# Hybrid mixer and branch layers: later order of blocks, and work by token halves

### What does this kernel compute?

```python
# hybrid mixer (layer 0 of the first block)
def conv_ssd_mixer(u, w_in, ...):
    proj = u @ w_in
    conv_in, z, xbc, dt_raw = jnp.split(proj, [s0, s1, s2], axis=-1)
    ya = conformer_conv(conv_in, ...)      # gate, 31-tap conv, layer norm over channels, silu
    yb = mamba2_ssd(z, xbc, dt_raw, ...)   # 4-tap conv, SSD scan, y * silu(z), rms_norm over channels
    return jnp.concatenate([ya, yb], axis=-1) @ w_out
...
# end of the first block, start of the second
h = h + 0.5 * rms_norm(swiglu(rms_norm(h, g[4]), ffn_w1[i, 1], ffn_w2[i, 1]), g[5])
h = layer_norm_2(x, ln_in_g, ln_in_b)
for layer in range(DEPTH):                 # the branch layers, DEPTH = 2
    proj = jnp.einsum('bsd,dc->bsc', h, w_in[layer])
    (rq, rk, rv, rg, hq, hf, hi, hg, sq, sk, sv, ga, gb, gc) = jnp.split(proj, split_points, axis=-1)
    ...
    h = layer_norm_2(DN_ALPHA * h + mix, ln_mix_g[layer], ln_mix_b[layer])
    ff = swiglu_2(h, ...) if layer % 2 == 0 else moe_swiglu(h, ...)
    h = layer_norm_2(DN_ALPHA * h + ff, ln_ffn_g[layer], ln_ffn_b[layer])
```

### What does the change do?

In the mixer the third xbc block (B and C of the scan) is made after the second gate and value blocks, and its convolution comes after the first taps of the other branch. The quarters of the z blocks are interleaved so that z of token half 0 is complete first. Gating, the norm's root, scaling, turning and the output rows of y go by token halves; the channel sums of the other branch stand between the chunks of the second half's rows. Centring and squaring go in two parts.

At the join of the two model blocks, each token half goes through the last rms norm and then at once through the layer norm; the layer norm's gain and bias are loaded a stage earlier (the gain into a free part of u). In both branch layers the first value block is made first, token half 0 and then half 1, each as soon as its half of h is turned and split; rq and rk follow. The splits of h's half 0 stand inside the norm's work on half 1 (`between`).

```diff
 # mixer, TensorE
-            for i in range(3):
+            for i in range(2):
                 pe_cols_fm(u, ("A", "xbc", i))
             for name, i, _ in KEYS_A[2:]:
                 pe_cols_fm(u, ("A", name, i))
+            pe_cols_fm(u, ("A", "xbc", 2))
...
-            z_quarters(0, 2, 3)
+            z_quarters(1, 0, 1)
             diagonal(0)
             rows(1)
-            z_quarters(1, 0, 1)
+            z_quarters(0, 2, 3)
...
             z_quarters(1, 2, 3)
             diagonal(1)
-            pe.wait_ge(sem("normed"), at("normed", ("A", "y", 1)))
-            pe_to_fm(y, KC, ("A", "y"))
-            claim(0, 1, 2, 3)
-            for k in range(KC):
...
+            turn_y(0)
+            rows_y(0, *range(KC))
+            turn_y(1)
+            rows_y(1, 0, 1, 2, 3)
+            pe.wait_ge(sem("conv_tap"), at("conv_tap", ("A half 1", TAPS - 1, 7)))
+            sums(4, hc, ("A", "sum"))
+            rows_y(1, 4, 5)
+            pe.wait_ge(sem("squared"), at("squared", ("A", 1)))
+            sums(5, sq_c, ("A", "sumsq"))
+            rows_y(1, 6, 7)
             pe_block_rows(yah, yal, KC, "mixA", ("A", "ya"), start=False)
 # mixer, ScalarE
-            z_out(0)
+            z_out(0, 0)
+            z_out(1, 0)
+            norm_y(0)
             exponents(1)
-            act_feed(4)
-            z_out(1)
+            z_out(0, 1)
+            z_out(1, 1)
             act_root_table()
...
+            turned_y(0)
+            act_feed(2)
+            norm_y(1)
+            act_feed(2)
+            turned_y(1)
 # mixer, VectorE
-            evicted(dve, "xbc_in", ("A", "xbc", 2))
-            dve_conv("ssm_tap", "A", xc, xp, 12, SCONV, "ssm_conv_w", None, range(12))
+            evicted(dve, "xbc_in", ("A", "xbc", 1))
+            dve_conv("ssm_tap", ("A", "x"), xc, xp, 12, SCONV, "ssm_conv_w", None, range(8))
...
-            taps(0, 5)
+            taps(0, 7)
+            evicted(dve, "xbc_in", ("A", "xbc", 2))
+            dve_conv("ssm_tap", "A", xc, xp, 12, SCONV, "ssm_conv_w", None, range(8, 12))
+            taps(7, 9)
...
-            taps(7, 11)
+            taps(10, 13)
             diagonal(0)
-            taps(11, 13)
+            gated(0)
             differences(1)
-            taps(13, 15)
+            taps(13, 14)
+            scaled(0)
             weighted(1)
...
-            taps(15, 19)
-            gated(0)
+            taps(14, 18)
             diagonal(1)
             gated(1)
-            taps(19, 21)
-            dve_recip(("A", "y"), rsd[:, 0:2], rot[:, 0:2])
...
-            taps(21, TAPS)
+            taps(18, 20)
+            scaled(1)
+            taps(20, TAPS)
 # norms
             for t in range(NT):
+                if key == "ln_in":
+                    dve_postnorm("ffn11", 0.5, "ln_in", (t,))
                 statistics(t)
+                if t and between is not None:
+                    between()
...
+                if key == "ffn11":
+                    pool_rows("ln_in", prev, a["ln_in_g_2"], a["ln_in_b_2"], first_gain)
                 pool_rows(key, prev, a["norm_g"][layer, g + 1])
...
-            pool_rows("ln_in", prev, a["ln_in_g_2"], a["ln_in_b_2"])
 # branch layers, TensorE
+        def pe_first_block_tm(key, h_key):
+            banks = next_pair(key)
+            halves = []
+            for t in range(NT):
+                if t == 0:
+                    pe_turn_h(h_key, (0, 1))
+                claim(banks[t])
+                cut = slice(t * P, (t + 1) * P)
+                for p in range(4):
+                    if t == 0:
+                        halves.append(pe_piece())
+                    high, low = halves[p]
+                    pe.wait_ge(sem("fm_split"), at("fm_split", (h_key, 2 * t + p // 2)))
+                    for k in (2 * p, 2 * p + 1):
+                        cols_of = slice((k % 2) * COLS, (k % 2 + 1) * COLS)
+                        m = products(bank(banks[t]), uh[:, k, cut], ul[:, k, cut], high[:, cols_of], low[:, cols_of],
+                                     first=(k == 0), last=(k == KC - 1))
...
+                    if t == 0 and p == 2:
+                        pe_turn_h(h_key, (2, 3))
+                    if t:
+                        piece_done(m)
...
-            pe_block_fm((l, "rq"), fm_key=("h", l), halves=True)
+            pe_first_block_tm((l, "rv", 0), ("h", l))
+            pe_block_fm((l, "rq"))
             pe_block_fm((l, "rk"))
-            for name in ("rv", "rg"):
-                for i in range(2):
-                    pe_block_tm((l, name, i))
+            pe_block_tm((l, "rv", 1))
+            for i in range(2):
+                pe_block_tm((l, "rg", i))
```

More of the change, by code:

```diff
@@ L658, in dve_prenorm, with act_postnorm_sums, act_postnorm_root @@
                     .then_inc(sem("normed"), mark("normed", (key, t)))
+        def act_postnorm_sums(key, t):
+            for half in range(2):
+                i = 2 * t + half
+                full_wait(act, 3 if key == "mixA" else i, key)
+                m = act.activation(junk[:, t, half * 512:(half + 1) * 512], acc[:, i, :], ACT.Square,
+                                   scale=D ** -0.5, accum_out=ssq[:, 4 + i:5 + i])
+                m.then_inc(sem("sumsq"), mark("sumsq", (key, i)))
+        def act_postnorm_root(key, t):
+            act.wait_ge(sem("sumsq"), at("sumsq", (key, 2 * t + 1)))
+            act.wait_ge(sem("first_sum"), at("first_sum", (key, t)))
+            act_root((key, t), rot[:, 2 + t:3 + t], ssq[:, 5 + 2 * t:6 + 2 * t], ssq[:, 2 + t:3 + t])
         def act_postnorm(key):
@@ L663, in act_postnorm, with dve_postnorm @@
             for t in range(NT):
[L664 to L676, removed]
+                act_postnorm_sums(key, t)
+                if key != "ffn11":
+                    act_postnorm_root(key, t)
+                elif t == 0:
+                    return
+        def dve_postnorm(key, factor, next_key, part=range(NT)):
+            if 0 in part:
+                dve.wait_ge(sem("rows_landed"), at("rows_landed", key))
+            for t in part:
                 for half in range(2):
@@ L689, in dve_postnorm, with dve_layernorm @@
                 dve.wait_ge(sem("acc_scaled"), scaled)
-                part = h_part(next_key, t) if next_key != "ln_in" or t else ("ln_in", "first")
+                h_key = h_part(next_key, t) if next_key != "ln_in" or t else ("ln_in", "first")
                 dve.scalar_tensor_tensor(out=h[:, t, :], in0=hn[:, t, :], scalar=rsd[:, 4 + t:5 + t], in1=h[:, t, :],
-                                         op0=ALU.mult, op1=ALU.add).then_inc(sem("h_ready"), mark("h_ready", part))
-        def dve_layernorm(key, with_acc, next_key):
+                                         op0=ALU.mult, op1=ALU.add).then_inc(sem("h_ready"), mark("h_ready", h_key))
+                if next_key == "ln_in":
+                    dve.wait_ge(sem("h_ready"), latest("h_ready"))
+        def dve_layernorm(key, with_acc, next_key, between=None):
             if with_acc == "experts":
@@ L733, in dve_layernorm @@
             for t in range(NT):
+                if key == "ln_in":
+                    dve_postnorm("ffn11", 0.5, "ln_in", (t,))
                 statistics(t)
+                if t and between is not None:
+                    between()
                 V(dve.scalar_tensor_tensor(out=h[:, t, :], in0=x[:, t, :], scalar=mv[:, 2 * t:2 * t + 1],
-                                           in1=rows[:, 0, :], op0=ALU.subtract, op1=ALU.mult))
+                                           in1=first_gain if key == "ln_in" else rows[:, 0, :], op0=ALU.subtract, op1=ALU.mult))
                 dve_recip((key, t), rsd[:, t:t + 1], rot[:, t:t + 1])
@@ L740, in dve_layernorm, with act_layernorm, pool_rows @@
                    .then_inc(sem("h_ready"), mark("h_ready", h_part(next_key, t)))
-        def act_layernorm(key):
-            act_root_table()
+        def act_layernorm(key, between=None):
+            if key != "ln_in":
+                act_root_table()
             for t in range(NT):
+                if key == "ln_in":
+                    act_postnorm_root("ffn11", t)
+                    if t == 0:
+                        act_postnorm_sums("ffn11", 1)
                 act.wait_ge(sem("variance"), at("variance", (key, t)))
                 act_root((key, t), rot[:, t:t + 1], mv[:, 2 * t + 1:2 * t + 2], eps5)
-        def pool_rows(key, previous, gain, bias=None):
+                if t == 0 and between is not None:
+                    between()
+        first_gain = u[:, 4:8, :].rearrange("p a b -> p (a b)")
+        def pool_rows(key, previous, gain, bias=None, place=None):
             if previous is not None:
                 pool.wait_ge(sem("h_ready"), at("h_ready", previous))
-            pool.dma_start(rows[:, 0, :], gain.partition_broadcast(P))\
+            pool.dma_start(rows[:, 0, :] if place is None else place, gain.partition_broadcast(P))\
```

(163 more changed lines are left out.)

22 lines of the change are left out of this document (10 added, 12 removed).

### What does the profiler show before the change?

One profiled execution on the slowest core, in us unless ns is written; L12 is line 12 of the kernel. 1 busy time (PEld: TensorE's weight loads), 2 busy tenths in 40 slices (PEclk: granted clock), 3 DMA queues, 4 the chain that ended last, 5 costly groups with the idle time before them and its releaser, 6 DMA issues.

```text
span 3369.2 us, 41757 instructions
## 1 busy us (share of the span) xinstructions
PE 3183.4 (94%) x15980; PEld 2669.2 (79%) x15980; DVE 2258.7 (67%) x2674; ACT 1868.8 (55%) x2452; POOL 14.4 (0%) x26
## 2 busy tenths in 40 slices
PE   6999889999999979999899899997999999999998
PEld 5888468788887867888688788886888888788886
DVE  4549855555545564656554647655898898898998
ACT  4442254544555435645444447463777777777775
POOL 0000000000000000000000000000000000000000
PEclk9999999999999989999899999997999999999999
DMA  8444255555435444534455344334999999999995
GB/s 271 163 154 150 75 182 187 181 187 174 132 101 194 137 169 166 178 125 150 163 193 179 128 152 174 125 125 162 345 357 354 342 357 354 339 360 353 356 356 186
DMA packets 381165, 719.10 MB, mean 213 GB/s; under 512 B 14025, under 2 KB 153743, under 8 KB 380847
## 3 DMA queue, kind: packets, MB, share of 16 engines
q1 hardware_dynamic: 376384, 707.71, 59.3%
q0 software_dynamic: 2368, 8.52, 0.7%
q10 hardware_dynamic: 2223, 0.31, 0.1%
HBM read 715.44 MB, written 1.05 MB: 213 GB/s over the span
## 4 chain that ended last, share of the span: by engine, by line
PE 87%; DVE 7%; ACT 4%; issue 1%; DMA 1%; ACTq 0%; DVEq 0%; POOL 0%; SPq 0%
PE duo L985 13%; PE duo L987 13%; PE duo L986 13%; PE acc L985 8%; PE acc L987 8%; PE acc L986 8%; PE aux L985 2%; PE aux L987 2%; PE aux L986 2%; PE duo L542 1%; PE duo L387 1%; PE duo L543 1%; PE duo L544 1%; PE aux L542 1%; PE aux L544 1%; PE aux L543 1%
## 5 line engine op out<-in xcount | busy, mean ns | idle before, releaser
L1557 DVE TENSOR_TENSOR weights_split<-w,weights_split 128x1024 fp32r<-128x1024 f32 x672 | 790.6, 1221 | 108.0 <-ACT weights_split L1536 106.4
L1536 ACT ACTIVATE weights_split<-w 128x1024 fp32r<-128x1024 f32 x672 | 677.7, 1057 | 247.7 <-PE duo L987 168.2
L985 PE MATMUL duo<-weights_split,u_high 128*128 128x512 f32 x1776 | 700.1, 394 | 11.9 <-issue 7.2
L987 PE MATMUL duo<-weights_split,u_low 128*128 128x512 f32 x1776 | 694.3, 391 | 0.0
L986 PE MATMUL duo<-weights_split,u_high 128*128 128x512 f32 x1776 | 693.9, 391 | 0.0
L416 DVE TENSOR_TENSOR w_low<-w,w_high 128x1024 fp32r<-128x1024 f32 x304 | 368.4, 1223 | 346.1 <-ACT w_high L407 345.5
L1102 DVE TENSOR_TENSOR weights_split<-w,weights_split 128x1024 fp32r<-128x1024 f32 x320 | 377.7, 1222 | 283.6 <-ACT weights_split L1090 283.4
L407 ACT ACTIVATE w_high<-w 128x1024 fp32r<-128x1024 f32 x304 | 317.9, 1056 | 362.4 <-PE acc L987 97.8
L1090 ACT ACTIVATE weights_split<-w 128x1024 fp32r<-128x1024 f32 x320 | 322.3, 1058 | 256.4 <-PE duo L987 155.4
L985 PEld LDWEIGHTS duo<-weights_split,u_high 128*128 128x128 f32 x1776 | 335.6, 189 | 80.9 <-issue 13.3
L987 PEld LDWEIGHTS duo<-weights_split,u_low 128*128 128x128 f32 x1776 | 334.9, 189 | 70.7
(11 more groups left out here) (407 smaller groups left out, 5042.3 us busy)
## 6 DMA issues: line engine op xcount, KB each, us to landing
w<-in_ffn_w_dram SPq DMA_DIRECT2D x132, 1024.0 KB, 7.7
w<-in_moe_w_gate_dram SPq DMA_DIRECT2D x112, 1024.0 KB, 7.1
w<-in_moe_w_up_dram SPq DMA_DIRECT2D x112, 1024.0 KB, 6.9
w<-in_moe_w_down_dram SPq DMA_DIRECT2D x112, 1024.0 KB, 8.2
w<-in_w_in_dram SPq DMA_DIRECT2D x92, 1024.0 KB, 7.2
w<-in_hyb_w_in_dram SPq DMA_DIRECT2D x18, 1024.0 KB, 7.4
w<-in_ffn_w_gate_dram SPq DMA_DIRECT2D x11, 1024.0 KB, 7.5
w<-in_ffn_w_up_dram SPq DMA_DIRECT2D x11, 1024.0 KB, 9.9
```

The costliest lines, as they stand in the source:

```text
L985: pe.matmul(bank_out, x_hi, w_hi, start=first, stop=False, skip_group_check=True)
L987: return pe.matmul(bank_out, x_lo, w_hi, start=False, stop=last, skip_group_check=True)
L1536: act.activation(units[:, place, 0, cut], src[:, cut], ACT.Copy).then_inc(sem("moe_high"), 1)
L1557: m = dve.tensor_tensor(units[:, place, 1, cut], src[:, cut], units[:, place, 0, cut], ALU.subtract)
```

### What were the times without the change?

| | before |
|---|---|
| time, median of 3 (lowest to highest) | 3372.24 us (3371.42 to 3374.1) |
| profiled execution: time / span | 3371.05 us / 3369.2 us |
| mean granted TensorE clock | 0.972 |
| TensorE matmul busy | 3183.4 us (94%) |
| VectorE busy | 2258.7 us (67%) |
| ScalarE busy | 1868.8 us (55%) |
| chain that ended last | TensorE 87%, VectorE 7%, ScalarE 4%, DMA 1% |
| HBM traffic | 213 GB/s over the span |

### What was expected?

TensorE, busy for 94% of the span, was taken as the bound, so only its idle stretches could be won. Terms 12 + 9 + 3.5 = 24.5 us off 3372.2 gave 3348 us, range 3340 to 3358 us.

### Did it help?

The edit hardly moved the run time (-0.4%).

The kernel after takes 3358.28 us (median of 6, 3354.18 to 3360.96) against 3371.83 us (median of 6, 3368.73 to 3374.1) for the kernel before in the same series: 13.6 us less. The ratio is 0.996, with a 95% interval of 0.9947 to 0.9973, which is 9 to 18 us. The forecast was 3348 us with a range of 3340 to 3358 us: the direction held, the gain is little more than half of the 24.5 us forecast, and the time lies just above the range.

What follows compares the result with a forecast made beforehand.

Steps and rivals of the forecast that it cites:

- The double norm, 9 us forecast: Before the branch layers: early gain and bias, first half carried alone; value block starts near 1226, not 1235.72: 9 us.
- The second layer's norm, 3.5 us forecast: Norm before layer 1: dense work, at 1878.42 before, starts about 4 us earlier on one half, net 3.5 us.
- The mixer, 12 us forecast: Hybrid mixer: the other branch's first dense piece moves from 434.37 to about 422, 12 us; not all of 6 + 14 us.
- wait of 6.13 us for the value block: Mixer: moving the last xbc block behind the value block takes VectorE's 6.13 us idle time out of its chain.
- the first half's 14 us of rows: Mixer: y's first-half output rows, 14 us, run in TensorE's 10.77 us wait while VectorE finishes the second half.
- called VectorE the limit of the whole stretch: Mixer: VectorE is the limit, idling 6.13 us for the last value block, then working without a gap.
- The strongest way to the other side: Table switches, awkward z order and weight pieces held twice as long outweigh the halves: near 3382 us; slower had chance 0.04.

### Why was the prediction right in direction and wrong in size?

The change made the kernel 13.6 us faster (0.996, 0.9947 to 0.9973) where 24.5 us had been forecast. The main cause of the gain is the double norm and the first value block by token halves: alone they took the kernel from 3372.6 to 3363.9 us. The mixer's part alone took it to 3368.3 us. The main cause of the shortfall is one term: the mixer was given 12 us and brought about 6, because two stops of TensorE ahead of the diagonal products cost it 9.4 us. Of the rest, 2.3 us are the double norm, and some 2 us stay open.

**The double norm, 9 us forecast.** The forecast had the bias load leave the chain and the value block start on the first token half, with the second half following almost without a wait. That held, and the stage fell from 33.2 to 24.6 us, 8.6 us. About 2 us of that are paid again at once, which the forecast did not have: from its first dense product to the scan of the first layer the kernel after takes 211.7 us (1220.43 to 1432.10), before 209.7 (1235.72 to 1445.44). The trace shows how. TensorE idles while the second half is normed, the granted clock falls to its lower level, and the first 14 products of the value block take 6.3 us, 0.43 us each for most of them, where they later go at 0.23: about 3.1 us lost. The kernel before lost about 2.1 us in the same way on smaller products. And the turning of the second half (0.87 us) now stands between the products. Net the place brought 6.7 us, and the kernel with the norms alone has the same 6.7. The first half's split also stood behind 3 us of norm steps of the second half (from 1216.38 to 1219.40), while TensorE waited 5.3 us for it; no run moved it. The windows of the kernel after, in the order of the profile (stretch, its length, busy time of TensorE, weight loads, VectorE, ScalarE and GpSimd, granted clock, DMA share, GB/s):

```profile
1213.00:1220.00 7.00, 1.97 (x8) 1.57 (x8) 5.03 (x12) 2.04 (x10) 0.00 (x0) 0.50 0.00 0
1220.00:1228.00 8.00, 7.57 (x23) 6.04 (x24) 3.72 (x9) 0.00 (x0) 1.58 (x3) 0.59 0.32 107
1228.00:1240.00 12.00, 11.96 (x74) 10.27 (x71) 6.75 (x13) 7.63 (x15) 0.00 (x0) 1.00 0.32 104
```

**The second layer's norm, 3.5 us forecast.** The size held: the stage fell by 4.9 us, and with 1.6 us paid back in the first block 3.3 us remain.

**The mixer, 12 us forecast.** The forecast had VectorE lose its wait of 6.13 us for the value block, and TensorE make the first half's 14 us of rows in the 10.77 us that it had waited for y. The first held. The second did not: the rows started at 388.91, where the kernel before began to turn both halves at 389.29, because the work ahead of them ended 8.2 us later, counted from the start of the stretch, and filled the wait. The step that failed is the one that called VectorE the limit of the whole stretch and took TensorE's order as free. Before, TensorE had stood still for only 1.4 us between 328 and 378 us: in that stretch it was nearly as full as VectorE. The change made this stop longer and added a second one.

- The third xbc block now comes last, so the scan's first differences come later: VectorE starts them at 343.45 instead of 341.15. The state products need the banks that these read, and TensorE waits 3.29 us for them instead of 1.43.
- Half 0 of the second z block now follows directly on half 0 of the first, in the same PSUM bank. TensorE must wait until ScalarE has emptied it, and ScalarE comes to that only after the exponentials, the state copies and a table load. That is 2.69 us more.

ScalarE's timeline in the kernel after shows the queue in front of that eviction:

```profile
347.03 1.91 ACT L2017 ACTIVATE arena<-arena 128x2048 f32<-128x2048 f32 x1 [7.77 <-DVE arena L2162]
348.85 1.32 ACT L2080 ACTIVATE arena<-acc 128x512 f32<-128x512 f32 x2
350.19 1.28 ACT L571 ACT_TABLE_LOAD   x1
351.48 0.60 ACT L571 ACTIVATE arena<-aux 128x512 f32<-128x512 f32 x1
```

With the two gaps the granted clock falls as well, and the products behind them slow down: the state products take 3.65 instead of 1.96 us, the z quarters 8.80 instead of 7.03. Windows of the kernel after:

```profile
342.00:346.00 4.00, 0.71 (x3) 0.15 (x2) 3.93 (x4) 0.00 (x0) 0.00 (x0) 1.00 0.00 0
346.00:349.00 3.00, 3.00 (x4) 0.93 (x4) 2.60 (x6) 1.97 (x2) 0.00 (x0) 0.50 0.00 0
349.00:352.00 3.00, 0.53 (x1) 0.00 (x0) 3.00 (x2) 2.83 (x4) 0.00 (x0) 0.93 0.00 0
352.00:361.00 9.00, 8.78 (x18) 3.86 (x19) 6.46 (x14) 0.08 (x1) 0.00 (x0) 0.81 0.01 2
```

Together that is 3.29 + 2.69 + 1.69 + 1.77 = 9.4 us ahead of the first diagonal products, where the kernel before lost 1.4. VectorE waits 6.12 us for those products, about what it had won at the value block. Here the granted clock of 0.50 is the lower of TensorE's two levels, 1.2 of 2.4 GHz. The Trainium skill ("TensorE: Matmul & The Clock Gate", What's actually happening) says the same of the engine: the slower state is the resting one, and activity releases the faster. The trace agrees: 1.00 up to the end of the first gap, 0.50 in the 3 us behind it, 0.81 in the 9 us from the second gap on, 1.00 again from 361 us.

What the mixer did win, 5.8 us from the first transposes of the scan's input to the other branch's rows, is 2.4 us at the end of y's rows and 3.4 us behind them: the wait there is 3.09 us instead of 6.52. That the second column sum now stands ahead of y's last rows would explain these 3.4 us; no run separates it.

The experiments show that the two stops cost this. With a bank for each z block the second stop went and the mixer's end came 4.5 us earlier. With half 0 of the second z block ahead of the state products as well, both stops went, the mixer took 91.3 us instead of 100.7 (before 106.5), 9.4 us less, which is the sum above, and the kernel 3348.18 us (ratio to before 0.9925, 0.9909 to 0.9942).

That this time equals the forecast of 3348 us is luck and does not make the forecast's sum right. In that kernel the mixer's stage wins 15 us where 12 were forecast, and the norms still win less than forecast; the errors cancel there, and the change that was forecast did not have these two edits.

**The strongest way to the other side** that the forecast named was a time near 3382 us: more table switches on ScalarE, z blocks in an awkward order and weight pieces held longer by the first block would stall TensorE for more than the halves save. The time did not come about, but one of the reasons acted. Z blocks in an awkward order, together with the later xbc block, took 9.4 of the 15.3 us that the mixer wins without the two stops; a bank for each z block alone gave 4.5 us back. The other two did not. Table switches on ScalarE did not become more: both profiled executions have 61 table loads, and VectorE never waited more than 0.4 us for ScalarE's exponentials. The pieces held twice as long by the first block made no new wait: TensorE's waits behind it are the 3.6 and 1.9 us that the kernel before has there too.

What stays open: the stages account for about 16 us, the medians for 13.6, within the interval. The profiled execution of the kernel after is 4 us faster than the median, and the runs that were not profiled left no trace. In the profiled executions of the mixer's part alone, the norms alone, and both kernels with separate banks, the same two stretches of the first branch layer took 2.8 us longer than in those of the kernels before and after, with the same idle time of TensorE ahead of them (3.63 and 2.89 us). Whether the unprofiled runs of the kernel after lost their time there too is not shown.

### What carries over to other kernels?

When work is moved into another engine's idle time, check the order of both in-order queues between the move and the place of the gain: TensorE idled 11 us in one place here and was nearly full in the 50 us ahead of it. A new order of blocks also changes who shares a PSUM bank: here two blocks that had been apart came to follow each other in one bank, the second waited until ScalarE had worked off what it had queued ahead of the eviction, and a bank for each took that wait away. A short gap can cost more than its length on TensorE: 6.0 us of waits here brought another 3.5 us at the lower clock, while the wait of 1.43 us in the kernel before brought next to nothing (the products behind it took 1.96 us, later ones of their form 1.88).

### What did the runs show of the hardware?

Two executions of the same instructions can differ by the granted clock while TensorE idles for the same time. In the kernel with separate z banks 20 us behind the first layer's scan were granted 0.91, in the kernel after 1.00, with TensorE idle for about 3 us in both; from products of the scan (at 1461.01 and 1462.41) to the layer's norm (1652.70 and 1652.54) it took 1.6 us longer (191.69 against 190.13). The windows of the kernel after and, below it, of the kernel with separate banks:

```profile
1480.00:1500.00 20.00, 16.98 (x81) 13.60 (x80) 14.90 (x19) 12.76 (x18) 0.00 (x0) 1.00 0.30 106
```

```profile
1479.00:1499.00 20.00, 17.11 (x75) 13.62 (x74) 13.64 (x18) 12.81 (x18) 0.00 (x0) 0.91 0.30 105
```

So a change worth 5 us here is read from the length of its stage; one span does not show it.

A table load on ScalarE took 1.28 us, and the activation behind it began 0.01 us after its end. The Trainium skill ("ScalarE: Activation LUTs", What ACT_TABLE_LOAD costs) has about 1283 ns for the load, which this agrees with, and another 1380 ns of draining for every switch, of which the rows of ScalarE around 350.19 us (above, in the account of the mixer) show nothing: the load began 0.02 us after the activation ahead of it ended.
